# Two-layer decoder step on eight cores: four of eleven feed-forward input chunks computed feature-major, gate in plain fp32

**Profiler page.** How to read it: one execution, slowest core, us unless ns; L and a number is a source line. 1 busy time by engine, 2 the same in 40 slices (tenths; PEclk the granted TensorE clock), 3 DMA queues, 4 the chain that set the end, 5 groups by cost and what they waited for, 6 DMA issues and landing times. The chain is left out here.

```text
span 438.3 us, 6055 instructions; the slowest of 8 cores (436.7 to 438.3 us)
## 1 busy us (share of the span) xinstructions
PE 423.9 (97%) x2103; PEld 284.5 (65%) x2103; DVE 364.9 (83%) x540; ACT 331.8 (76%) x488; POOL 32.3 (7%) x55
## 2 busy tenths in 40 slices
PE   6999999999999999989999999999999999999994
PEld 6899986666778736656656666546654665566663
DVE  3658669979766589879899999789996988999994
ACT  4655657668766678589989999789674698999983
POOL 1005212000112100000000000200020000000010
PEclk9899999999999999999999999999999999999998
DMA  7999999999997657999999999999999999999921
GB/s 177 297 339 261 341 341 337 344 305 333 349 340 246 197 187 226 302 316 346 338 332 309 338 343 334 309 337 348 339 316 335 335 333 310 341 334 347 321 111 29
DMA packets 38705, 131.75 MB, mean 301 GB/s; under 512 B 4937, under 2 KB 7321, under 8 KB 38466
## 3 DMA queue, kind: packets, MB, share of 16 engines
q1 hardware_dynamic: 38288, 130.91, 91.3%
q10 hardware_dynamic: 386, 0.45, 0.3%
HBM read 128.58 MB, written 2.76 MB: 300 GB/s over the span
## 5 line engine op out<-in xcount | busy, mean ns | idle before, releaser
L1208 DVE TENSOR_TENSOR w_lo<-w_raw,w_hi 128x1024 fp32r<-128x1024 f32 x97 | 119.1, 1260 | 19.7 <-ACT w_hi L877 19.5
L877 ACT ACTIVATE w_hi<-w_raw 128x1024 fp32r<-128x1024 f32 x97 | 99.9, 1053 | 29.0 <-PE ps L512 12.1
L510 PE MATMUL ps<-w_hi,h_hi 128*73 128x512 f32 (+1 forms) x196 | 78.2, 399 | 1.5 <-DVE w_lo L1208 1.1
L1208 DVE TENSOR_TENSOR w_lo_keys<-w_raw_keys,w_hi 128x1024 fp32r<-128x1024 f32 x58 | 69.5, 1221 | 10.9 <-ACT w_hi L877 10.9
L511 PE MATMUL ps<-w_hi,h_lo 128*73 128x512 f32 (+1 forms) x196 | 77.2, 394 | 0.0
L877 ACT ACTIVATE w_hi<-w_raw_keys 128x1024 fp32r<-128x1024 f32 x58 | 59.8, 1049 | 11.7 <-PE ps L512 11.6
L512 PE MATMUL ps<-w_lo,h_hi 128*73 128x512 f32 (+1 forms) x144 | 56.6, 393 | 0.0
L510 PEld LDWEIGHTS ps<-w_hi,h_hi 128*73 128x73 f32 (+1 forms) x196 | 27.9, 142 | 20.8 <-issue 3.2
L512 PE MATMUL ps<-w_lo_keys,h_hi 128*73 128x512 f32 (+1 forms) x102 | 40.1, 393 | 0.0
L1208 DVE TENSOR_TENSOR w_lo<-w_raw,w_hi_more 128x1024 fp32r<-128x1024 f32 x30 | 36.1, 1221 | 2.7 <-ACT w_hi_more L877 2.7
L511 PEld LDWEIGHTS ps<-w_hi,h_lo 128*73 128x73 f32 (+1 forms) x196 | 28.0, 143 | 15.6
(11 more groups left out here) (216 smaller groups left out, 802.2 us busy)
## 6 DMA issues: line engine op xcount, KB each, us to landing
w_raw<-in_w_all SPq DMA_DIRECT2D x84, 512.0 KB, 19.0
w_raw_keys<-in_w_all SPq DMA_DIRECT2D x60, 512.0 KB, 18.7
w_raw<-in_w_ret SPq DMA_DIRECT2D x45, 512.0 KB, 18.4
w_raw_more<-in_w_all SPq DMA_DIRECT2D x20, 512.0 KB, 19.2
w_raw_keys<-in_w_ret SPq DMA_DIRECT2D x17, 512.0 KB, 17.7
x_tokens<-in_x_tokens SPq DMA_DIRECT2D x1, 2560.0 KB, 24.5
w_raw_keys<-in_states SPq DMA_DIRECT2D x3, 512.0 KB, 18.6
out_ret_s<-w_raw_keys SPq DMA_DIRECT2D x3, 512.0 KB, 7.5
```

The costliest lines, as they stand in the source:

```text
L510: pe.matmul(out, xh, wh, start=first, stop=False)
L877: fn(split(w)[0], raw(w), ACT.Copy).then_inc(hi_ready, 1)
L1208: tt(split(w)[1], raw(w), split(w)[0].bitcast(F32), ALU.subtract).then_inc(lo_ready, 1)
```

**Timings so far.**

| what | value |
|---|---|
| time, median of 3 runs | 440.16 us (439.77 to 440.29) |
| span of the profiled execution, slowest core | 438.3 us (cores 436.7 to 438.3) |
| the profiled core's mean granted clock | 0.994 |
| TensorE matmul busy | 423.9 us, 97% |
| TensorE weight load busy | 284.5 us, 65% |
| VectorE busy | 364.9 us, 83% |
| ScalarE busy | 331.8 us, 76% |
| DMA | 131.75 MB, mean 301 GB/s |

**Reference program.**

```python
def rms_norm(x, g):
    y = x * lax.rsqrt(jnp.mean(x * x, axis=-1, keepdims=True) + NORM_EPS)
    return y * g

def conv_ffn(h, ffn_state, w_in, conv_w, conv_b, w_down):   # h (.., 1024), w_in (1024, 2*2816), w_down (2816, 1024)
    up, gate = jnp.split(h @ w_in, 2, axis=-1)
    ext = jnp.concatenate([ffn_state, up], axis=1)
    a = dwconv_valid(ext, conv_w) + conv_b                  # depthwise, width 3, along tokens
    return (jax.nn.silu(a) * gate) @ w_down, ext[:, -2:]
```

**Patch.** Chunks 4, 6, 8 and 10 of each feed-forward hold 128x128 blocks of weights and move activations. Their input panels are laid out in memory by blocks of columns: two for up, two for gate. For up, the high block meets high and low activations side by side (146 columns) and the low block meets the high ones (74 columns); VectorE adds the two halves (`fold`). The two gate panels are not split: they and the activations are multiplied in plain fp32 (73 columns). The results stand feature-major, so these chunks have no evacuation to rows and no transposes; their activations are therefore multiplied by the norm's factor beforehand, and split once more (`HN`). TensorE's queue alternates, one for one, the 512-column matmuls of a row chunk and of the down panels with the narrow matmuls of the column chunk after it. The order of panels in memory, of splits and of the small steps on ScalarE and VectorE follows that. The number of bytes loaded is the same.

```diff
-LAG = 4
+SINGLES, PAIRS = 3, 4
+ROWS = SINGLES + PAIRS
...
+def pair_base(l, m):
+
+    return W_FFN[l] + IN * SINGLES + (IN + 2 + IN + 2) * m
+
+
+def ffn_in(l, i, p):
+
+    if i < SINGLES:
+        return W_FFN[l] + IN * i + p
+    return pair_base(l, (i - SINGLES) // 2) + (0, 1, 3, 4)[p]
+
+
+def ffn_cols(l, i, p):
+
+    return pair_base(l, (i - SINGLES) // 2) + (2, 6, 8, 11)[p]
+
+
+def ffn_down(l, i, kk):
+
+    if i < 2 * PAIRS:
+        return pair_base(l, i // 2) + ((5, 7), (9, 10))[i % 2][kk]
+    return pair_base(l, PAIRS) + 2 * (i - 2 * PAIRS) + kk
+
+
+def by_columns(i):
+
+    return i > SINGLES and (i - SINGLES) % 2 == 1
+
+
+def row_chunk(n):
+
+    return n if n < SINGLES else SINGLES + 2 * (n - SINGLES)
+
+
+UNSPLIT = set(WHOLE) | {ffn_cols(l, i, p) for l in range(2) for i in range(CHUNKS) if by_columns(i) for p in (2, 3)}
+
+
+def split_panels(l):
+
+    return [w for w in range(W_FFN[l], W_FFN[l] + FFN_PANELS) if w in WHOLE or w not in UNSPLIT]
+
+
...
-            XG = sb("x_gained", [P, D], F32, s)
+            with ExitStack() as g:
+                XG = sb("x_gained", [P, D], F32, g)
+            HN = sb("h_normed", [P, KD, 2, NT], F32R, s)
...
+                def columns(m, s):
+
+                    i = SINGLES + 2 * m + 1
+                    if s < 32:
+                        t, k = s // 16, s % 16 // 2
+                        low = (s + k // (KD - 1)) % 2
+                        w = ffn_cols(l, i, t)
+                        if s == 0:
+                            pe.wait_ge(hn_lo, l + 1)
+                            if m >= 1:
+                                pe.wait_ge(up_copied, base + i - 1)
+                        if s % 16 == 0:
+                            panel_ready(w)
+                        part = split(w)[low][:, k * P:(k + 1) * P]
+                        both = HN[:, k, :, :].rearrange("p a n -> p (a n)")
+                        if low:
+                            done = pe.matmul(PS[:, 6, 2 * t * NT:2 * t * NT + NQ], part, both[:, 0:NQ], start=False, stop=False)
+                        else:
+                            done = pe.matmul(PS[:, 6, 2 * t * NT:(2 * t + 2) * NT], part, both, start=k == 0, stop=k == KD - 1)
+                        if s % 16 == 15:
+                            done.then_inc(panel_used, 1)
+                        return
+                    t, k = s // 8 - 4, s % 8
+                    w = ffn_cols(l, i, 2 + t)
+                    if k == 0:
+                        raw_arrived(pe, "w", w)
+                        if t == 0 and m >= 1:
+                            pe.wait_ge(z_mul, base + i - 1)
+                    done = pe.matmul(PS[:, 7, t * NT:(t + 1) * NT], raw(w)[:, k * P:(k + 1) * P], HF[:, k, 0:NT],
+                                     start=k == 0, stop=k == KD - 1)
+                    if k == KD - 1:
+                        done.then_inc(panel_used, 1)
+
+                def three_and_columns(out, xh, xl, w, at, first, last, used, m, s):
+
+                    wh, wl = (part[:, at:at + 512] for part in split(w))
+                    pe.matmul(out, xh, wh, start=first, stop=False)
+                    columns(m, s)
+                    pe.matmul(out, xl, wh, start=False, stop=False)
+                    columns(m, s + 1)
+                    done = pe.matmul(out, xh, wl, start=False, stop=last)
+                    if used:
+                        done.then_inc(panel_used, 1)
+                    columns(m, s + 2)
+
+                def rows_and_columns(m, p, bank):
+                    w = ffn_in(l, SINGLES + 2 * m, p)
+                    panel_ready(w)
+                    for kk in range(2):
+                        k = 2 * p + kk
+                        three_and_columns(PS[0:NT, bank, :], HH[:, k, 0:NT], HL[:, k, 0:NT], w, 512 * kk,
+                                          k == 0, k == KD - 1, kk == 1, m, 6 * p + 3 * kk)
+
+                def down_and_columns(i, kk, m, s):
+                    if kk == 0:
+                        pe.wait_ge(z_lo, (CHUNKS - 1) * l + i + 1)
+                    w, k = ffn_down(l, i, kk), 2 * i + kk
+                    panel_ready(w)
+                    for c in range(2):
+                        three_and_columns(PS[0:NT, 4 + c, :], ZH[:, k, 0:NT], ZL[:, k, 0:NT], w, 512 * c,
+                                          k == 0, False, c == 1, m, s + 3 * c)
+
...
-                    pe.wait_ge(z_lo, (CHUNKS - 1) * l + i + 1)
-                    for kk in range(2):
-                        down(ffn_down(l, i) + kk, ZH, ZL, 2 * i + kk, 4)
-                        if i == CHUNKS - 1 - LAG and kk == 0:
...
+                for m in range(PAIRS):
+                    n = SINGLES + m
+                    pe.wait_ge(ug_ready, ROWS * l + n - 1)
+                    for p in range(IN):
+                        rows_and_columns(m, p, n % 2)
+                        if m == 0 and p == 0:
+                            transpose_ug(SINGLES - 1)
+                    down_and_columns(2 * m, 0, m, 24)
+                    transpose_ug(n)
+                    down_and_columns(2 * m, 1, m, 30)
+                    down_and_columns(2 * m + 1, 0, m, 36)
+                    down_and_columns(2 * m + 1, 1, m, 42)
+                i = 2 * PAIRS
+                pe.wait_ge(z_lo, (CHUNKS - 1) * l + i + 1)
+                for kk in range(2):
+                    down(ffn_down(l, i, kk), ZH, ZL, 2 * i + kk, 4)
+                i += 1
+                down_last(ffn_down(l, i, 0), ZH, ZL, 2 * i, z_lo, (CHUNKS - 1) * l + i, 2, 4, norm + 1)
                 if l == 1:
-                    last_quarters(ffn_down(l, i), ZH, ZL, 2 * i, 4)
+                    last_quarters(ffn_down(l, i, 0), ZH, ZL, 2 * i, 4)
 
             ffn(0, 1)
 
...
+                def up_columns(i):
+                    act.wait_ge(panel_used, ffn_cols(l, i, 1) + 1)
+                    fn(UPC[:, 2 * i:2 * i + 2, 2:], cols(6, 4, NT).rearrange("p (t a) n -> p t a n", a=2)[:, :, 0, :],
+                       ACT.Copy).then_inc(up_first, 1)
...
+                    if i == 1:
+                        act.wait_ge(hn_ready, l + 1)
+                        fn(HN[:, :, 0, :], HF[:, :, 0:NT], ACT.Copy).then_inc(hn_hi, 1)
...
+                for m in range(PAIRS):
+                    r, at = SINGLES + 2 * m, IN * SINGLES + 10 * m
+                    if m >= 1:
+                        z_hi_chunk(r - 1)
+                    hi_ahead(at)
+                    if m == 0:
+                        up_copy(SINGLES - 1)
+                        z_hi_chunk(1)
+                    hi_ahead(at + 1)
+                    if m == 0:
+                        silu(2)
+                    hi_ahead(at + 2)
+                    if m == 0:
+                        z_hi_chunk(2)
+                    hi_ahead(at + 3)
+                    evac(SINGLES + m)
+                    hi_ahead(at + 4)
+                    hi_ahead(at + 5)
+                    up_copy(SINGLES + m)
+                    up_columns(r + 1)
+                    hi_ahead(at + 6)
+                    silu(r)
+                    conv_taps(r + 1)
+                    hi_ahead(at + 7)
+                    silu(r + 1)
+                    z_hi_chunk(r)
+                    hi_ahead(at + 8)
+                    hi_ahead(at + 9)
 
             act.wait_ge(small_in, 16)
...
+                def fold(i):
+                    dve.wait_ge(up_first, PAIRS * l + (i - SINGLES) // 2 + 1)
+                    up = UPC[:, 2 * i:2 * i + 2, 2:]
+                    tt(up, up, cols(6, 4, NT).rearrange("p (t a) n -> p t a n", a=2)[:, :, 1, :], ALU.add).then_inc(up_copied, 1)
...
                         dve.wait_ge(z_lo, base - l + i - 1)
-                    tt(AC[:, i % 2, 2:4, :], AC[:, i % 2, 0:2, :], cols(2 + i % 2, 4, NT)[:, 2:4, :], ALU.mult).then_inc(z_mul, 1)
+                    if by_columns(i):
+                        dve.wait_ge(panel_used, ffn_cols(l, i, 3) + 1)
+                        gate = cols(7, 2, NT)
+                    else:
+                        n = i if i < SINGLES else (i + SINGLES) // 2
+                        gate = cols(2 + n % 2, 4, NT)[:, 2:4, :]
+                    tt(AC[:, i % 2, 2:4, :], AC[:, i % 2, 0:2, :], gate, ALU.mult).then_inc(z_mul, 1)
 
                 def z_lo_chunk(i):
...
+                    if i == 1:
+                        dve.wait_ge(rb_t, l + 1)
+                        tt(HF[:, :, 0:NT], HF[:, :, 0:NT], PS[:, 7:8, 0:NT].broadcast_to([P, KD, NT]), ALU.mult).then_inc(hn_ready, 1)
+                    lo_ahead(at)
+                    if i == 2:
+                        z_lo_chunk(0)
+                    lo_ahead(at + 1)
+                    if i == 1:
+                        dve.wait_ge(hn_hi, l + 1)
+                        tt(HN[:, :, 1, :], HF[:, :, 0:NT], HN[:, :, 0, :].bitcast(F32), ALU.subtract).then_inc(hn_lo, 1)
...
+                for m in range(PAIRS):
+                    r, at = SINGLES + 2 * m, IN * SINGLES + 10 * m
+                    if m >= 1:
```

(135 more changed lines are left out.)

**Outcome.** Run time went up by 2.8%.

The kernel took 451.98 us (median of 4 runs, 451.66 to 452.61) against 439.97 us for the kernel before on the same chip: ratio 1.0281, 95% interval 1.0266 to 1.0295, so 12.0 us slower. The profiled span is 449.8 us against 438.3 us.

What follows compares the result with a forecast made beforehand. TensorE and DMA were taken to bound the feed-forwards together. Of 18 us saved on TensorE most is hidden by transfers: the last panel ScalarE's evacuation needs near 412 us plus 22 us gives a span near 436 us; predicted 437.5 us, 431 to 444.

Steps and rivals of the forecast that it cites:

- TensorE and the DMA engines were both full before: Feed-forwards: 512-column matmuls start 0.23 us apart; DMA share 1.00, a 512 KB panel every 1.58 us, its six matmuls 1.38 us.
- The gain on TensorE: Each of eight chunks: rows 5.5 us and transposes 0.22 us become 3.5 us of narrow matmuls, 2.2 us less, 18 us.
- The gate term: Column chunk's fp32 gate matmuls: about 0.1 us each, from 0.47 us for 512 columns, 0.067 us by scale, plus dearer load.
- The step that failed outright: ScalarE's evacuation stands behind the split of a panel nine to twelve places on; the last such panel lands near 412 us.
- were not the limit: VectorE and ScalarE lose 16 panel splits, which the prediction said did not limit the kernel.
- The other side: Slower, chance 0.33: 128-column weight loads don't hide, 0.06 us for 384 narrow matmuls, and ScalarE's panel waits stall TensorE; 446 us.
- landing panels cap what a faster TensorE can bring: Most of TensorE's 18 us can't reach the end: bytes are the same, transfers stay full until about 417 us.
- A span of 436 us: Kernel's end: last such panel near 412 us, then split, remaining down panels and final norm, 22 us; 2 to 3 us less.

**Why the prediction missed.**

The main cause of the 12 us is the order of ScalarE's queue. The evacuation of a pair's row chunk was put behind splits of panels that TensorE wants much later, and ScalarE, not idle for more than 0.9 us at a time, came to it 5.7 us after the rows were done. TensorE stood for 4.5 us in each feed-forward and then ran at 1.2 GHz for some 5 us: in the first feed-forward seven steps took 4.9 us where two of 0.30 us and five of 0.41 us make 2.7 us, so 2.2 us more, and in the second 2.6 us more. With the evacuations of all pairs moved to the front, and beside them only one split of each later pair moved ahead of a step of z, the kernel took 440.74 us in place of 451.98 us, 1.0016 of the kernel before in place of 1.0281: 11.2 of the 12.0 us.

Point by point:

- That TensorE and the DMA engines were both full before, with 0.23 us a matmul and 1.58 us a panel, held: the DMA share stayed 1.00 in the changed kernel and transfers ended at about 418 us again.
- The gain on TensorE was forecast as 2.2 us for each column chunk, 18 us in all. For up the estimate was close: a narrow matmul adds 0.30 - 0.23 = 0.07 us (forecast 0.066 and 0.055). For gate it was not: 0.41 - 0.23 = 0.18 us, forecast 0.1. The chunk costs 32 x 0.067 + 16 x 0.18 = 5.0 us against 5.5 + 0.2 us for rows and transposes, so 0.7 us gained, 5.6 us in all. The gate term began with a misread row, "fp32 costs 0.47 us for 512 columns": the row has 1.88 us for four records, but a plain fp32 matmul is two records, and the code has two matmuls there. So one takes 0.94 us, four times the 0.23 us of fp32r, and scaled to 73 columns 0.13 us and not 0.067 us. That is most of the 0.18 us.
- The other 0.05 us may be weight loading; no run shows it by itself. On the page of the changed kernel a load of 128 columns has 189 ns and one of 73 has 143 ns, 0.84 ns a column, so by an estimate from these rows 128 columns fill 0.107 us, longer than the 0.067 us stream of one fp32 record of 73 columns. The page "TensorE: Matmul & The Clock Gate" of the Trainium skill, section "LDWEIGHTS (loading the stationary operand)", has load time go by columns alone, at 0.83 ns each. The difference between the two rows agrees with it; the records themselves are 0.08 us longer than its figure.
- The step that failed outright is "the evacuation stands behind the split of a panel nine to twelve places on, which must have landed", with only the landing counted against it. The place was right, the price wrong: what delayed the evacuation was the time of the splits themselves (1.05 us each), of the small steps between them and of short waits for VectorE, and no split there waited for a panel. The forecast said that the splits of ScalarE and VectorE "were not the limit"; the busy shares before, 76% and 83%, leave room for that, but say nothing about the order within the queue.
- The other side was named as 446 us, from weight loads that don't hide and from ScalarE waiting for panels. Neither was the cause: with 24 of the 32 narrow up matmuls left out ahead of the wait in each feed-forward the kernel took 452.5 us, as the evacuation came no earlier, and no split waited for a DMA in the feed-forwards of the changed kernel. The clock's fall behind the long wait, 4.8 us in all, was not in the forecast.
- That landing panels cap what a faster TensorE can bring is borne out in part, once the evacuations are early. With half of the gate matmuls left out beside them, 11 us less for TensorE by its own rows, the kernel took 441.0 us in place of 440.7 us, and splits waited for panels eight times, 6.4 us, from 396 us on. But TensorE also waited 8.0 us for VectorE to add the halves of up, and a wait of 3.3 us near the end put it at the lower clock. A span of 436 us on the slowest core was reached in no run; how much of that is the panels' landing stays open.

Open stays a rest. The waits and the slower clock sum to 2 x (4.5 + 1.6 + 1.3) + 4.8 = 19.6 us, less 5.6 us gained, 14.0 us where 12.0 us were measured. And the 1.6 us wait for VectorE in each feed-forward was moved but never removed: with the first pair's evacuation early the kernel took 447.0 us, and with the transposes one panel later beside it 446.7 us.

**What to carry to other kernels.**

On an engine that takes its steps in order, a short step that another engine will wait for belongs ahead of work done for later. When TensorE's work is reordered, write down for each of its waits where the releasing step stands in the other queue and how much stands before it, also where that engine's busy share leaves room. Before pricing a matmul from a row of the trace, count in the code how many matmuls the row's records are: here two records were one plain fp32 matmul. And see before anything else whether the transfers leave room for the gain: here they were full, and the best order only reached the old time.

**What the runs showed of the hardware.**

- A wait of 4.5 us on TensorE was followed by 1.2 GHz until 228 us, and one of 2.0 us by the same 0.76 us steps; the waits of 1.3 and 1.6 us weren't (steps of 0.30 us right behind them). The length of the wait alone doesn't decide it: with narrow matmuls left out a wait of 1.8 us was followed by the lower clock, and with half of the gate matmuls left out and all evacuations early one of 2.1 us was not (at 226.4 us, with steps of 0.30 us behind it).
- A plain fp32 matmul shows as two records, each with a weight load. Of 512 columns it took 0.94 us (1.88 us for two), four times an fp32r one. Of 73 columns it adds 0.18 us behind a 512-column one, against 0.07 us on average for the fp32r ones of 146 and 74 columns.
- Narrow fp32r matmuls between those of 512 columns cost little more than their columns: 0.05 us on average by 0.45 ns a column, 0.07 us measured, each with a 128-column load of 0.107 us by the estimate above.
